# The input projection of a hybrid trunk layer: small columns, modulation sums and the first convolution rearranged

**Profiler page.** The page is one execution under the profiler, slowest core; times in us unless marked ns, Lnnn a source line. Parts: engine busy times, 40 slices in busy tenths (PEclk is TensorE's granted clock), DMA queues, the critical chain, the costliest instruction groups (busy, mean ns, idle before and its releaser), DMA issues. The chain is left out here.

```text
span 1544.7 us, 21871 instructions
## 1 busy us (share of the span) xinstructions
PE 1406.5 (91%) x8304; PEld 1049.5 (68%) x8304; DVE 699.3 (45%) x1267; ACT 415.9 (27%) x810; POOL 312.9 (20%) x450
## 2 busy tenths in 40 slices
PE   5999999999999999899798997899999999999664
PEld 1678776767898888455545546678888888888521
DVE  2657776402655664577565315442222222222255
ACT  2212021314645545333132012422222222222111
POOL 0200001002112210454353120021111111211172
PEclk9999799999999999999888898799999999999988
DMA  9645411129200000100111400189999999998695
GB/s 362 200 155 181 149 55 55 55 85 421 106 1 1 1 1 2 31 12 1 62 41 69 173 0 1 73 340 390 390 377 378 380 393 392 391 385 304 222 390 220
DMA packets 101058, 279.78 MB, mean 181 GB/s; under 512 B 22609, under 2 KB 39251, under 8 KB 99580
## 3 DMA queue, kind: packets, MB, share of 16 engines
q1 hardware_dynamic: 85148, 235.55, 41.6%
q0 software_dynamic: 15840, 43.28, 7.3%
HBM read 230.97 MB, written 64.52 MB: 191 GB/s over the span
## 5 line engine op out<-in xcount | busy, mean ns | idle before, releaser
L2672 PEld LDWEIGHTS PS<-arena 128*128 128x128 f32 x2240 | 258.0, 192 | 43.9 <-ACT arena L3160 27.2
L2672 PE MATMUL PS<-arena 128*128 128x128 f32 x2240 | 263.3, 276 | 4.9 <-DMA arena<-in_exp_w_down 3.5
L2976 DVE TENSOR_SCALAR arena<-PS,arena 128x1024 f32<-128x1024 f32 x70 | 89.9, 1284 | 141.5 <-PE PS L2680 141.5
L2680 PE MATMUL PS<-arena 128*128 128x512 f32 x280 | 137.8, 614 | 0.8 <-DVE arena L2969 0.8
L851 PE MATMUL PS<-arena 128*128 128x320 f32 x384 | 111.4, 445 | 1.5 <-DVE arena L1268 1.5
L856 PE MATMUL PS<-arena 128*128 128x320 f32 x384 | 107.3, 432 | 0.0
L3166 ACT ACTIVATE arena<-PS 128x128 f32<-128x128 f32 x70 | 19.4, 278 | 312.8 <-PE PS L2672 158.4
L2969 DVE TENSOR_TENSOR arena<-arena,PS 128x128 f32<-128x128 f32 x70 | 20.2, 288 | 183.0 <-ACT arena L3166 121.3
L851 PEld LDWEIGHTS PS<-arena 128*128 128x128 f32 x384 | 74.4, 196 | 33.1 <-issue 4.9
L856 PEld LDWEIGHTS PS<-arena 128*128 128x128 f32 x384 | 73.0, 190 | 30.4
L864 PE MATMUL PS<-arena 128*128 128x256 f32 (+1 forms) x400 | 89.7, 383 | 0.0
(11 more groups left out here) (467 smaller groups left out, 2184.6 us busy)
## 6 DMA issues: line engine op xcount, KB each, us to landing
arena<-in_exp_w_gate SPq DMA_DIRECT2D x70, 512.0 KB
arena<-in_exp_w_up SPq DMA_DIRECT2D x70, 512.0 KB
arena<-in_exp_w_down SPq DMA_DIRECT2D x70, 512.0 KB
y_rows<-arena SPq DMA_DIRECT2D x70, 512.0 KB
y_rows<-cst SPq DMA_DIRECT2D x1, 21504.0 KB, 58.4
arena<-in_w_in SPq DMA_DIRECT2D x16, 1024.0 KB, 6.2
arena<-in_w_mod SPq DMA_DIRECT2D x32, 512.0 KB, 3.6
arena<-in_w_mod SPq DMA_DIRECT2D x4, 2048.0 KB, 15.0
```

The source lines that it names most:

```text
L2672: mm = pe.matmul(PS[:, bank, 0:P], w[:, k, :], xT[j % 2][:, k, :], start=k == 0, stop=k == KT - 1)
L2680: mm = pe.matmul(PS[:, 4 + 2 * (j % 2) + half, :], hid[j % 2], ed[j][:, 512 * half:512 * half + 512], start=True, stop=True)
L2976: dve.tensor_scalar(yb[j].rearrange("p (h n) -> p h n", h=2), PS[:, 4 + 2 * (j % 2):6 + 2 * (j % 2), :], gate_col[j % 2], None, ALU.mult). ...
```

**Timings so far.**

- median of three runs: 1532.4 us (1531.02 to 1533.92)
- profiled execution: 1546.5 us, its span 1544.7 us
- TensorE busy: 1406.5 us, 91% of the span
- VectorE busy: 699.3 us, 45%
- ScalarE busy: 415.9 us, 27%
- projection on TensorE: from 42.3 us to about 371 us
- half of an "f" output, 16 records: 4.47 us as a rule
- "t" output, 16 records of 256 columns: 3.72 us alone, 10.63 us for three in a row

**Task.**

```python
def _adaln(cond, w_mod, b_mod):
    m = jax.nn.silu(cond) @ w_mod + b_mod          # 1024 -> 6 * 1024, for two conditions
    return m.reshape(cond.shape[0], 6, D_MODEL)

def _mixing(h, states, prm, lb, rows):
    proj = f32(h @ prm['w_in'])
    qa, ka, va, ga, aa, ba, qb, ib, gb, fb, qc, kc, vc, oc, ic, fc, ud = _split(proj, IN_SIZES)
    ya, st_a = _gdn_mixer(qa, ka, va, ga, aa, ba, ...)   # starts with silu(dwconv([q, k, v], gdn_conv))
    yb, st_b = _hgrn_mixer(qb, ib, gb, fb, ...)
    yc, st_c, st_n, st_m = _mlstm_mixer(qc, kc, vc, oc, ic, fc, ...)
    yd = _hyena_mixer(ud, ...)                           # starts with a width 3 dwconv of ud
    y = jnp.concatenate([ya, yb, yc, yd], axis=-1) @ prm['w_out']

def _block(x, mod, states, prm, lb, rows):
    shift1, scale1, gate1, shift2, scale2, gate2 = (mod[:, j][:, None, :] for j in range(6))
    h = _rmsnorm(x, prm['norm1_g']) * (1 + scale1) + shift1
    y, new_states = _mixing(h, states, prm, lb, rows)
    x = x + gate1 * y
    h = _rmsnorm(x, prm['norm2_g']) * (1 + scale2) + shift2
    x = x + gate2 * _moe(h, ...)
```

**Change tried.** The 32 small columns lose their own five outputs: each of their products is issued ahead of the product of the mLSTM values (`vc`) with the same token tile, into the other bank of the pair, and `vc` moves to where they were. The modulation sums are no longer rows that are copied and turned: for each of 8 blocks of 128 features and 2 conditions one product has 128 columns of the accumulated array as its weights (every eighth word) and one column of ones as its moving data, and gives a column at once. The 16 of them are issued between the products of outputs 5, 15, 21 and 26. The first convolution is split into channel blocks 0 to 3, after the first set of chunks, and 4 and 5, after the second; before, it ran as a whole after the last set. The activations on its result move from output 33's place in the list (`UD`, before) to output 21, and the Hyena blocks (`ud`) and the pieces of work beside them move with the new order.

```diff
-        SUM_AFTER = (5, 13, 20, 27)
-        mod_row2 = part(r2_at + 14884, 512)
+        COLUMNS_WITH = (5, 15, 21, 26)
...
         GROUPS = [("qa", 0, "f"), ("ka", 0, "f"), ("va", 0, "f"), ("ib", 0, "t"), ("fb", 0, "t"), ("fb", MW, "t"),
-                  ("small", 0, "s"), ("qb", 0, "f"), ("vc", 0, "t"), ("ud", 0, "f"), ("ud", MW, "f"), ("ud", 2 * MW, "f"),
+                  ("vc", 0, "t"), ("qb", 0, "f"), ("ud", 0, "f"), ("ud", MW, "f"), ("ud", 2 * MW, "f"),
                   ("qc", 0, "f"), ("kc", 0, "f"), ("ga", 0, "f"), ("gb", 0, "f"), ("oc", 0, "f")]
...
-                def mod_sums(j):
-
-                    pe.wait_ge(mod_taken, j + 1)
-                    pe.wait_ge(mod2_mul, 2 * KT * (j + 1))
-                    for c in range(2):
-                        by_m = mod_acc[c].rearrange("p (n m) -> p m n", m=KT)
-                        for h in range(2):
-                            r = 32 * (2 * c + h)
-                            mm = pe.matmul(PS[r:r + 2, 6, :].rearrange("p (m n) -> p m n", m=4), ones[:, 0:2],
-                                           by_m[:, 4 * h:4 * h + 4, :], start=True, stop=True)
-                    mm.then_inc(mod2_ready, 1)
-
-                def mod_columns(j, b):
-
-                    if b == 0:
-                        pe.wait_ge(mod_copied, 4 + 4 * (j + 1))
-                    else:
-                        pe.wait_ge(mod_rows, 1 + 4 * j + b)
-                    r = 32 * b
-                    for m in range(4):
-                        a = 2 * (4 * b + m)
-                        mm = pe.transpose(PS[:, 6, a:a + 2], mod_row2[r:r + 2, P * m:P * m + P], ident[r:r + 2, r:r + 2])
-                    mm.then_inc(mod_rows, 1)
+                def mod_column(j, a):
+
+                    k, c = a // 2, a % 2
+                    if a == 0:
+                        pe.wait_ge(mod2_mul, 2 * KT * (j + 1))
+                    mm = pe.matmul(PS[:, 6, 16 * j + a:16 * j + a + 1], mod_acc[c][:, k:D:KT], ones[:, 0:1], start=True, stop=True)
+                    if a == 2 * KT - 1:
+                        mm.then_inc(mod2_ready, 1)
...
-                    elif n == UD - 3:
+                    elif n == UD + 1:
                         decay_sums()
-                    elif n == UD + 3:
+                    elif n == UD + 2:
                         l2_part(0)
                         l2_part(1)
-                    elif n == UD + 4:
+                    elif n == UD + 3:
                         l2_part(2)
                         l2_part(3)
-                    elif n == UD + 5:
+                    elif n == UD + 4:
                         l2_part(4)
                         prefix_rows()
...
                             pe.matmul(PS[:, b0, 0:TOK // 2], w[:, k, i * P:(i + 1) * P], hT[:, k, 0:TOK // 2],
                                       start=(k == 0), stop=(k == KT - 1))
+                            if n in COLUMNS_WITH:
+                                mod_column(COLUMNS_WITH.index(n), k)
                         for k in range(KT):
                             if n == 0:
                                 pe.wait_ge(hT_pro, k + 1)
+                            if n in COLUMNS_WITH:
+                                mod_column(COLUMNS_WITH.index(n), KT + k)
                             mm = pe.matmul(PS[:, b1, 0:TOK // 2], w[:, k, i * P:(i + 1) * P], hT[:, k, TOK // 2:TOK],
                                            start=(k == 0), stop=(k == KT - 1))
                     else:
...
-                        rhs = w_small if kind == "s" else w
                         for k in range(KT):
-                            mm = pe.matmul(PS[:, b0, 0:rhs.shape[2]], src[:, k, i * P:(i + 1) * P], rhs[:, k, :],
+                            if n in COLUMNS_WITH:
+                                mod_column(COLUMNS_WITH.index(n), 2 * k)
+                                mod_column(COLUMNS_WITH.index(n), 2 * k + 1)
+                            if name == "vc":
+                                pe.matmul(PS[:, b1, 0:32], src[:, k, i * P:(i + 1) * P], w_small[:, k, :],
+                                          start=(k == 0), stop=(k == KT - 1))
+                            mm = pe.matmul(PS[:, b0, 0:MW], src[:, k, i * P:(i + 1) * P], w[:, k, :],
                                            start=(k == 0), stop=(k == KT - 1))
                     mm.then_inc(proj_ready, 1)
-                    if n in SUM_AFTER:
-                        mod_sums(SUM_AFTER.index(n))
...
-                def mod_rows_out(j):
+                def mod_take(j):
                     dve.wait_ge(mod2_ready, j + 1)
-                    for b in range(4):
-                        dve.tensor_copy(mod_row2[32 * b:32 * b + 2], PS[32 * b:32 * b + 2, 6, :]).then_inc(mod_copied, 1)
-
-                def mod_take(j):
-                    dve.wait_ge(mod_rows, 5 + 4 * j)
-                    dve.tensor_tensor(modT[:, 2 + j].rearrange("p k c -> p c k"),
-                                      PS[:, 6, 0:32].rearrange("p (c k two) -> p c k two", c=2, two=2)[:, :, :, 0],
-                                      spread(bmod[:, 2 + j], 1, 2), ALU.add).then_inc(mod_taken, 1)
-
+                    dve.tensor_tensor(modT[:, 2 + j], PS[:, 6, 16 * j:16 * j + 16].rearrange("p (k c) -> p k c", c=2),
+                                      spread(bmod[:, 2 + j], 2, 2), ALU.add).then_inc(mod_taken, 1)
+
+                def delta_conv(ks):
+
+                    dve.wait_ge(proj_taken, ks[-1] + 1)
+                    for tap in range(5):
+                        for k in ks:
+                            src = pre[:, k, tap:tap + CONV_W]
+                            if tap == 0:
+                                i = dve.tensor_scalar(cbuf[:, k, :], src, tapsT[:, k, 0:1], None, ALU.mult)
+                            else:
+                                i = dve.scalar_tensor_tensor(out=cbuf[:, k, :], in0=src, scalar=tapsT[:, k, tap:tap + 1],
+                                                             in1=cbuf[:, k, :], op0=ALU.mult, op1=ALU.add)
+                        if tap < 4:
+                            dve_order.done(i)
+                    i.then_inc(gdn_conv_read, 1)
+
+                dve.wait_ge(taps_ready, 1)
                 for q in range(CHUNKS):
                     j, k = q // KT, q % KT
                     if q in (KT + 2, 2 * KT + 2):
                         siren_phase(q // KT - 1)
                     dve.wait_ge(mod2_in[q % 2], 16 * (q // 2 + 1))
                     if k == 0 and j > 0:
-                        mod_rows_out(j - 1)
-                    elif k == KT - 1 and j > 0:
                         mod_take(j - 1)
...
                         i.then_inc(mod2_mul, 1)
-
+                    if q == KT - 1:
+                        delta_conv((0, 1, 2, 3))
+                    elif q == 2 * KT - 1:
+                        delta_conv((4, 5))
...
-                mod_rows_out(3)
-                dve.wait_ge(proj_taken, 6)
-                dve.wait_ge(taps_ready, 1)
-                for tap in range(5):
-                    for k in range(6):
...
+                mod_take(3)
                 dve.wait_ge(scal_ps, 1)
...
-                mod_take(3)
                 hyena_conv(0)
...
+                SILU_AT = FB_END
...
-                    elif n == UD:
+                    elif n == SILU_AT:
                         silu_qkv()
-                    elif n == UD + 1:
+                    elif n == UD + 2:
                         act.wait_ge(scal_done, 1)
...
                     elif name == "vc":
-                        act.activation(mv[:, i, :, 0:HD], PS[:, b0, 0:MW].rearrange("p (h n) -> p h n", h=4),
+                        act.activation(mv[:, i, :, 0:HD], PS[:, b0, 0:MW].rearrange("p (h n) -> p h n", h=4), ACT.Copy)
+                        act.activation(smt[:, i].rearrange("p g (par pt) -> p g par pt", par=2),
+                                       PS[:, b0 + 1, 0:32].rearrange("p (g pt par) -> p g par pt", pt=2, par=2),
                                        ACT.Copy).then_inc(proj_taken, 1)
```

More of the change, by code:

```diff
@@ L259, in trunk_program @@
         LAST = len(OUTPUTS) - 1
-        slotted = [g for g, (_, _, kind) in enumerate(GROUPS) if kind != "s"]
         def outputs_before(g):
@@ L270, in trunk_program @@
         UD, QC, GA, GB_, OC = (first_output(a) for a in ("ud", "qc", "ga", "gb", "oc"))
-        FB_END, SMALL_END = first_output("small"), first_output("qb")
+        FB_END, SMALL_END = first_output("vc"), first_output("qb")
         CHUNKS_BY = {3: 6, 4: 8, 5: 12, 6: 16, 7: 22, 8: 28, 9: 32}
@@ L533, in load_w_in @@
                 def load_w_in(n):
-                    name, extra, _ = GROUPS[slotted[n]]
+                    name, extra, _ = GROUPS[n]
                     c0 = IN_OFF[name] + extra
@@ L571, in _ @@
                 q = 0
-                for n in range(3, len(slotted)):
-                    free = outputs_before(slotted[n - 3] + 1)
+                for n in range(3, len(GROUPS)):
```

(18 more changed lines are left out.)

**After the run.** The kernel now needs 1.6% more time.

| | before | with the change |
|---|---|---|
| median | 1531.99 us (1531.02 to 1533.92) | 1556.92 us (1552.32 to 1562.64) |
| ratio | | 1.0159, 95% interval 1.0127 to 1.0192 |
| same pair, second series | 1536.57 us | 1559.38 us; ratio 1.0167, 1.0142 to 1.0191 |
| traced execution, span | 1544.7 us | 1556.4 us |
| projection ends, the scores start | 371.65 us | 385.05 us |

The change made the kernel 1.6% slower. So the two spans are not compared; the start of the scores is.

What follows compares the result with a forecast made beforehand. TensorE's instruction time and few waits were taken to set the projection's end. Work 10 us shorter, less a wait of about 8.4 us, left 1.6 us gained; 5.5 us of half clock made it about 4 us slower: 1536 us, range 1525 to 1552.

Steps and rivals of the forecast that it cites:

- work taken out: TensorE in the projection: modulation sums, row turns, five small outputs, a wait and a half-clock loss removed, together 35.6 us.
- work added: TensorE in the projection: 80 products of 32 columns and 128 of one column; 208 at 0.123 us each cost 25.6 us.
- one new wait: TensorE ahead of output 21: about 8.4 us for the third set of chunks, 25.9 us against five outputs of 17.5 us.
- the first failed step: One-column products on TensorE: each bound by its weight load, priced at 0.123 us like a small-output product at full clock.
- the second failed step: Output 21 on TensorE: probably starts at half clock after 8 us without a product, costing 5.5 us, two thirds of 8.3.
- Stages behind only shift: Behind the projection: later stages move in time with its end and add no loss of their own; no size given.

**Why the prediction was wrong: one-column products cost more, and they held the clock down.**

The forecast was about 4 us slower, 1536 us, from work taken out, work added, one new wait and some half clock. The direction was right; the time was 1557 us, beyond the 1552 at which its range ended.

- **Main cause.** The 64 one-column products. With them alone undone, the sums formed as rows again and everything else of the change kept, the projection ended 21.9 us earlier than with the change and the kernel was 0.4% faster than before (ratio 0.9956, 0.9932 to 0.9979), against 1.6% slower with them. The small columns beside the mLSTM values, the early convolution and the moved Hyena blocks are a gain: 8.5 us at the end of the projection.
- **The price of a column product, the first failed step.** It was taken from a record of 32 columns, 0.123 us, whose weights are adjacent words. The new products take every eighth word as weights. At full clock the median of their loads was 312 ns in outputs 5 and 26 and 334 in output 15, against 190 for loads of the same size beside them, and a record cost 0.17 to 0.21 us. That makes about 25 us, against 15.7 in the sum. With adjacent words in place of the stride, and nothing else changed, the loads fell to 190 ns and a record to 0.11 us. At half clock the layout made no such difference: 333 ns from adjacent words, 336 from every eighth. The Trainium skill ("SBUF — State Buffer", the note in "Door 1: The DMA port swizzle") says that SBUF has lines of 16 bytes and that each access that crosses to a new line pays a penalty. This case's traces agree at full clock, where words 32 bytes apart made the load 1.7 times as long, and show no such penalty at half clock. The Trainium skill ("TensorE: Matmul & The Clock Gate", "LDWEIGHTS (loading the stationary operand)") gives a load as its columns divided by 1.2, in ns, an estimate of 107 ns for 128. The trace shows 190 ns for these float32 loads and 312 to 334 for the same 128 columns with a stride, both at full clock, and the measurement decides.
- **The clock, the second failed step, by place.** 5.5 us were counted, in output 21 alone. Output 21 did lose about 5.7, but the whole loss was about 11.6: 2.0 in output 15, 2.6 in outputs 16 to 20 and 1.3 behind output 21 were counted nowhere. The granted clock fell to 0.50 within output 15, with no wait ahead of it, 3 us after its column products began in one trace and 7.5 us in the other. It recovered in outputs 16 to 20, was 0.50 through all 17.7 us of output 21, and came back 2.8 us into output 22. With the columns left out the wait ahead of output 21 was longer, 10.9 us against 4.9, and yet the clock was full again after 7 us of output 21. So the wait can start the half clock, and the column products keep it. They do so from adjacent words as well: with those, output 21 stood at 0.50 throughout. That the half clock would make a column product dearer, which the count assumed, did not show: four records took 0.76 us at either clock, and the loss was in the wide and the small ones.
- **The new wait.** It was expected at 8.4 us and was 4.9. The reasoning held (five outputs against a chain of 24.6 us on VectorE, forecast as 25.9), but outputs 16 to 20 took 20.1 us in place of 17.5, by the clock, and filled part of it. The chain on VectorE is also why cheaper column products alone helped little: with adjacent words the wait grew to 10.8 us and the projection ended only 5 us earlier. Of these 10.8 us 4.2 go with a collision that nobody had counted: the last multiply-add of VectorE took 5.47 us in place of 1.28, begun while GpSimd squared the queries and keys. That GpSimd slows it is inferred from three such overlaps in three runs; no run moved the GpSimd product by itself.
- **The small columns.** Forecast 0.123 us per record ahead of a wide product, measured 0.11. Right.
- **"Stages behind only shift", the third failed step, its cause open.** Only half the measured loss is the projection: 13.4 and 11.2 us in two traces, against 25 and 23 us timed. A plain delay put into the kernel before, which moved the end of its projection by 14 us, cost 14.6 us, so the delay itself is not the reason for the rest. Nor do the other parts of the change bring it: with the sums as rows again the projection ended 8.5 us earlier than before and the kernel was 4 to 7 us faster. In both traces of the changed kernel the stretch from the last expert block to the first gathered row is 14.6 and 14.2 us against 12.1 and 12.2, and the expert blocks are 1 to 3 us longer than before, 3 to 5 us in all. The other 5 to 8 us are open. Each kernel was traced in a longer and a shorter form of the stages behind the projection: 1173.1 and 1159.7 us before, 1171.3 and 1162.9 with the change (one stretch of them takes 26.5 us at a clock of 0.87 or 23.9 at 1.00). Compared form by form, the change took 1.8 us less in the longer one and 3.2 us more in the shorter. The mean granted clock was 0.953 to 0.958 in seven of eight executions of the changed kernel and 0.959 to 0.967 in the seven of before that ran beside the second series, so the change may meet the longer form more often; why was not found.

**What to carry to other kernels.**

Price a tiny matmul by its weight load, and price that load by the layout of its weights: here, at full clock, a stride of eight words cost 1.7 times the load of adjacent ones. Hang such products on wide outputs if at all: beside records of 320 columns (outputs 5 and 26) the clock stayed at 1.00, beside those of 256 (outputs 15 and 21), with twice as many column records to each, it was halved and the wide records lost most by it. And before making a step cheaper, look for the chain on another engine that it waits for next, and for what a third engine does at that time.

**What was not expected of the hardware.**

- A weight load of 128 by 128 float32 took 190 ns from adjacent words and 312 to 338 ns from every eighth word at full clock. At half clock the medians were 333 and 336 ns: the stride then cost next to nothing.
- The clock fell in output 15 without any idle time on TensorE, while four one-column records stood ahead of each two of 256 columns, 3 us after they began in one trace and 7.5 us in the other. With adjacent words the output was over after 6.6 us, at 1.00 in both traces of such kernels; whether it would have fallen later is open.
- VectorE's multiply-add over 1024 words took 1.28 us on adjacent words and 2.06 us when it read one operand with a stride of eight words. Begun while GpSimd worked through 128 by 2560 words, one took 5.47 us in two traces and 6.12 us in a third.
